# An encoder layer's tile on eight cores: LRU channels, output projection and norm placed inside the attention blocks

## The chip, the cores and the metric

The kernel runs on all 8 cores of one Trainium2 chip. Each core works alone on its own share of the batch: four prompt sequences of 2048 frames and four short decode groups of 16 frames. The metric is the time on the device of the slowest core, in microseconds. The program is the same on each core, and the cores exchange nothing.

## The reference, cut to what matters

One layer, applied to a prompt batch (32 x 2048 x 1024) and a decode batch (32 x 16 x 1024):

```
xn   = rms_norm(x) ; proj = xn @ w_in                       # 1024 -> 2560
u, g, q, k, v = split(proj)                                  # 512 columns each
uc   = causal_conv(u, width 4)
r, i = sigmoid(uc @ w_a + b_a), sigmoid(uc @ w_x + b_x)      # 8 diagonal blocks of 64 x 64
a    = exp(8 * r * log_sigmoid(lambda)) ; b = sqrt(1 - a*a) * (i * uc)
h_t  = a_t * h_(t-1) + b_t                                   # scan over time
y_lru = gelu(g) * h
y_att = softmax(q k^T / 8 + rel_bias) v                      # own chunk of 64 and 8 chunks before it
x    = x + concat(rms_norm(y_lru), rms_norm(y_att)) @ w_out
xn   = rms_norm(x)
x    = x + (silu(xn @ w_gate) * (xn @ w_up)) @ w_down        # d_ff = 2816
y    = rms_norm(x)
```

The returned states are the last three rows before the convolution, the last h, and the last 512 rows of k and v.

## The kernel before, in words

**Tiles.** A core walks through 16 prompt tiles of 512 tokens (four per sequence, numbered t = 0 to 3) and then one decode tile of 64 tokens. `run_tile` writes all instructions of a tile. Within a prompt tile the tokens form four blocks of 128, numbered b or m, and the LRU width forms four channel groups of 128, numbered c.

**Order of work.** Nothing is planned at run time. Every call of `P.op` or `P.dma` appends an instruction to the list of one engine, and each engine works through its list strictly in that order. `P._deps` adds waits on semaphores from the buffers that an instruction reads and writes. So the order of the calls in `run_tile` is the order on each engine's queue, SP's and POOL's DMA issues included.

**Stages of a prompt tile.**
- In-projection (L695): 16 output groups for u, g, q, k. After the eighth, channels 0 and 1 go through `lru_front`, `lru_chainA` and `lru_sqrt`. Then v (L728), and in a sequence's last tile k in row form also, with stores of k and v.
- `lru_front(c)`: the convolution on DVE (L576, L580), a bf16 copy on ScalarE (L592), two gate matmuls on TensorE (L596, L599) into two PSUM banks. In a last tile POOL also issues the prompt_conv store and then clears the edge of upre (L591), which waits for that store.
- `lru_chainA(c)`: ScalarE squares g (L608), POOL forms the gelu's argument (L610, L612), ScalarE does tanh, tanh, exp, exp, tanh (L614 to L622), DVE two products (L623, L625). `lru_sqrt(c)` is one ScalarE square root (L631), for which another table is loaded; the next exponential (L838) needs the old table again.
- `lru_chainB(c)`: DVE product (L638), scan (L641) and the product with the gate into actT (L654), which waits for the v projection as the last reader of actT; POOL squares the result (L657). In a last tile POOL issues the prompt_lru store, which reads the scan's buffer T4. T4 is shared by channels c and c + 2.
- `lru_ssl(c)`: four one-column matmuls that sum those squares (L663). `lru_finish`: DVE reduces the sums of all four channels (L669), POOL takes the powers (L672 to L678), giving one factor per token, RL, and its inverse.
- Attention block m: ten units for t >= 1 (two groups of four heads, five key blocks; fewer for t = 0). `qk` is the scores (L825), for three of five with bias matmuls (L834), and the exponential on ScalarE (L838). `pv_` is the product with v (L848). Scores run two units ahead of values. After the last unit of a head group, DVE normalises it (L760, L763).
- `finish_blocks`: ScalarE squares each block's output (L772), POOL turns the sums into factors (L778 to L784), DVE scales to bf16 (L790), TensorE transposes (L796), and ScalarE or DVE copies into actT (L800, L802).
- Output projection: for each block 16 matmuls of 512 columns (L1003) and two residual additions on DVE, scaled by RL (L1008).
- n2, by `norm_transpose`: ScalarE squares a block of X (L520), POOL two operations (L509, L512), DVE scales (L524), TensorE transposes eight times (L530), ScalarE (even b) or DVE (odd b) copies into actT (L536, L539).
- FFN: gate and up (L1025 and after), down (L1048), the final norm, the store; the next tile's first norm runs beside the down projection.

**Order around attention.** Before the change the four blocks run as two pairs. The pair (2, 3) begins with front, chainA and sqrt of channels 2 and 3. Each block m is preceded by chainB(m) and followed by ssl(m). After block 3 come lru_finish, finish_blocks of all four, the four projections, and the four n2.

**Weights.** A ring of six slots is filled by SP in the order of use; `consumed` lets the next loads be issued. PSUM banks psA are taken in rotation by `nextA`, scores use two banks psS, values two banks psO; the sums of L663 lie in psO[1].

Of the kernel before, what the change touches and what calls it, by code (L numbers as in the profile page):

```python
# [9 lines left out]
ALU = mybir.AluOpType  # L10
# [15 lines left out]
B_OUT = [6, 7]  # L26
# [131 lines left out]
def build(NSEQ, SEQ, NS, DSEQ=16, dbg=None):  # L158
# [42 lines left out]
    with ExitStack() as es:  # L201
# [339 lines left out]
        def run_tile(T):  # L541
# [262 lines left out]

            if kind == "p":
# [48 lines left out]
                for pr in range(2):  # L854
                    ms = (2 * pr, 2 * pr + 1)
                    if pr == 1:
                        for m in ms:
                            lru_front(m)
                        for m in ms:
                            lru_chainA(m)  # L860
                        for m in ms:
                            lru_sqrt(m)
                    for m in ms:
                        lru_chainB(m)
                        um = [(i, u) for i, u in enumerate(units) if u[0] == m]
                        n = len(um)
                        for x in range(min(2, n)):
                            qk(um[x][1], um[x][0])
                        for x in range(n):
                            pv_(um[x][1], um[x][0])  # L870
                            if x + 2 < n:
                                qk(um[x + 2][1], um[x + 2][0])
                        lru_ssl(m)
                lru_finish()
                finish_blocks([0, 1, 2, 3], 128)
            else:
# [116 lines left out]
                finish_blocks([0], 64)  # L993

            if dbg is not None and dbg.endswith("_att"):
                P.mute = True
            for b in range(nb):
                a0, a1 = nextA(), nextA()
                for k in range(8):
                    sl = cur_slot[B_OUT[k // 4]]  # L1000
                    wv = wring[:, sl, :].rearrange("p (k c) -> p k c", k=4)
                    for half, a in enumerate((a0, a1)):
                        P.op("pe", lambda e, a=a, k=k, wv=wv, b=b, half=half: e.matmul(  # L1003
                            psA[a][0:nr, :], lhsT=actT[:, k, b * 128:b * 128 + nr],
                            rhs=wv[:, k % 4, half * 512:(half + 1) * 512], start=(k == 0), stop=(k == 7)),
                            reads=[ring_b[sl], actT_b[b]], writes=[psA_b[a]], signal=(k == 7))
# [5 lines left out]
            for blk in B_OUT:  # L1012
                consumed(T, blk)
# [156 lines left out]
```

How the kernel before makes its waits and increments, by code:

```python
    def _deps(self, eng, reads, writes, skip=None):  # L69
        deps = {}
        for b in reads:
            for k, v in b.w.items():
                deps[k] = max(deps.get(k, 0), v)
        for b in writes:
            for k, v in b.w.items():
                deps[k] = max(deps.get(k, 0), v)
            for k, v in b.r.items():
                deps[k] = max(deps.get(k, 0), v)
        pek = self._key(self.sem["pe"])
        for k, v in deps.items():
            if eng == "pe" and k == pek:
                continue
            if skip is not None and k == skip[0] and v < skip[1]:
                continue
            if self.waited[eng].get(k, 0) >= v:
                continue
            self.waited[eng][k] = v
            sem = self.semid[k]
            self.streams[eng].append(lambda e, s=sem, vv=v: e.wait_ge(s, vv))
# [10 lines left out]
    def op(self, eng, fn, reads=(), writes=(), signal=True):  # L100
# [5 lines left out]
        sem = self.sem[eng]  # L106
        k = self._key(sem)
        if signal:
            self.cnt[eng] += 1
            v = self.cnt[eng]
            self.streams[eng].append(lambda e, f=fn, s=sem: f(e).then_inc(s, 1))
        else:
            v = self.cnt[eng] + 1
# [21 lines left out]
    def wait_all(self, eng, chans):  # L135
        for ch in chans:
            if ch.count:
                k = self._key(ch.sem)
                if self.waited[eng].get(k, 0) < ch.count:
                    self.waited[eng][k] = ch.count
                    self.streams[eng].append(lambda e, s=ch.sem, v=ch.count: e.wait_ge(s, v))
```

The softmax here doesn't subtract the row's maximum and nothing guards it: scores larger than these inputs give would overflow.

## Time and profile before

| what | value |
|---|---|
| time of the slowest core, median of 2 runs | 5214.27 us (5212.59 to 5215.94) |
| the profiled execution's own time | 5230.91 us |
| its span, slowest core (core 0) | 5229.3 us |
| spans of the eight cores | 5109.3 to 5229.3 us |
| mean granted clock of TensorE, core 0 | 0.856 |
| busy: TensorE, weight load, DVE, ScalarE, POOL | 66%, 34%, 30%, 31%, 11% |
| the chain that ended last | PE 58%, ACT 10%, DMA 8%, issue 7%, DVE 5% |
| matmuls of the FFN, gate and up (L1025) | 5984, 1269.2 us busy |
| matmuls of the output projection (L1003) | 1040, 256.9 us busy |

The page's names are PE for TensorE, PEld for its weight loads, DVE for VectorE, ACT for ScalarE, POOL for GpSimd, SP for the queue of the loads. A busy share is an average over stages; the rows further down come from single tiles, in microseconds from the span's start. A row of the timeline merges equal neighbouring instructions, so its x says how many. The bracket at its end is the engine's idle time just before and what ended it.

### The profile page before, as it was taken

The numbers are of one execution on the slowest core, as the hardware profiler recorded it, in microseconds if no ns is written. First come the engines' busy times: TensorE is split into PE (matmuls) and PEld (weight loads), VectorE is DVE, ScalarE is ACT, GpSimd is POOL, SyncE is SP. The second block draws the span as 40 slices with busy tenths as digits, with TensorE's granted clock in tenths as the row PEclk, the third lists the DMA queues.
The fourth block names the chain that finished last, engine by engine and source line by source line (L and its number), as shares of the span: only waits on it lengthen the run. The fifth ranks groups of instructions, "written<-read, shape, count | busy, mean of one in ns | idle before, by whom it ended". The sixth has DMA issues, their size and how long they took to land.

```text
span 5229.3 us, 61011 instructions; the slowest of 8 cores (5109.3 to 5229.3 us)
## 1 busy us (share of the span) xinstructions
PE 3462.1 (66%) x20644; PEld 1762.5 (34%) x20644; DVE 1555.0 (30%) x2345; ACT 1636.1 (31%) x2764; POOL 560.6 (11%) x1069
## 2 busy tenths in 40 slices
PE   0004878777496969695787878675969686867414
PEld 0002334333343434342333434333434343433203
DVE  0112333332233333332333333332333333323111
ACT  0224242422314151523232333324141525132012
POOL 0001010101101010101110111111010101011020
PEclk9998888988797979897897979897979898988756
DMA  3883232426233323327242414153232323262684
GB/s 94 254 276 137 101 137 89 149 81 135 63 118 120 144 94 110 117 105 153 73 165 81 157 65 173 60 144 75 98 140 106 121 105 129 108 140 73 92 69 152
DMA packets 154518, 628.30 MB, mean 120 GB/s; under 512 B 31448, under 2 KB 56032, under 8 KB 100456
## 3 DMA queue, kind: packets, MB, share of 16 engines
q1 hardware_dynamic: 136616, 556.17, 34.2%
q0 software_dynamic: 17600, 68.24, 4.3%
q8 instruction: 173, 2.83, 0.3%
q14 instruction: 129, 1.06, 0.1%
HBM read 556.11 MB, written 70.86 MB: 120 GB/s over the span
## 4 chain that ended last, share of the span: by engine, by line
PE 58%; ACT 10%; DMA 8%; issue 7%; DVE 5%; POOL 2%; SPq 2%; another core or an unknown queue 0%; ACTq 0%; DVEq 0%; POOLq 0%
PE psA L1025 24%; PE psA L1048 12%; PE psA L695 7%; PE psA L1003 5%; DMA prompt_conv<-upre 3%; ACT pT L838 3%; PE psS L825 2%; DMA wring<-wsc 2%; PE psO L848 2%; SPq L126 2%; PE psA L728 2%; PE psA L530 2%; PE psS L834 2%; DVE big L580 1%; DVE xsb L524 1%
## 5 line engine op out<-in xcount | busy, mean ns | idle before, releaser
L1025 PE MATMUL psA<-actT,wring 128*128 128x512 bf16 (+1 forms) x5984 | 1269.2, 376 | 20.4 <-DVE actT L539 15.1
L1025 PEld LDWEIGHTS psA<-actT,wring 128*128 128x128 bf16 x5984 | 572.7, 100 | 713.3 <-issue 72.0
L695 PE MATMUL psA<-actT,wring 128*128 128x512 bf16 (+1 forms) x2176 | 506.3, 396 | 316.5 <-DMA wring<-wsc 111.1
L1048 PE MATMUL psA<-wring,big 128*128 128x512 bf16 (+1 forms) x2860 | 637.5, 380 | 23.3 <-DVE X L1059 20.3
L1029 ACT ACTIVATE scrF<-psA 128x512 f32<-128x512 f32 (+1 forms) x374 | 215.1, 575 | 1110.6 <-PE psA L1025 1103.7
L530 PE MATMUL psA<-ident,xsb 128*128 128x128 bf16 (+1 forms) x1040 | 101.5, 257 | 645.2 <-DVE xsb L524 645.1
L1031 DVE SCALAR_TENSOR_TENSOR scrF<-scrF,psA 128x512 f32<-128x512 f32 (+1 forms) x374 | 246.9, 660 | 718.0 <-ACT scrF L1029 711.2
L695 PEld LDWEIGHTS psA<-actT,wring 128*128 128x128 bf16 x2176 | 213.6, 104 | 604.4 <-issue 404.2
L848 PE MATMUL psO<-vext,pT 128*128 128x65 bf16 x2240 | 184.5, 211 | 326.1 <-ACT pT L838 319.0
L1048 PEld LDWEIGHTS psA<-wring,big 128*128 128x128 bf16 (+1 forms) x2860 | 277.8, 98 | 359.9 <-issue 40.7
L838 ACT ACTIVATE pT<-psS 128x512 bf16<-128x512 f32 x560 | 326.3, 596 | 212.9 <-PE psS L834 139.8
L530 PEld LDWEIGHTS psA<-ident,xsb 128*128 128x128 bf16 (+1 forms) x1040 | 81.4, 115 | 678.8 <-issue 664.9
L509 POOL TENSOR_SCALAR st<-st 128x1 f32<-128x1 f32 (+1 forms) x195 | 36.7, 188 | 2369.9 <-ACT xsb L520 1838.6
L825 PE MATMUL psS<-qT,kT 128*128 128x128 bf16 x2240 | 270.7, 258 | 0.0
L1035 DVE SCALAR_TENSOR_TENSOR big<-scrF,psA 128x512 bf16<-128x512 f32 (+1 forms) x374 | 246.8, 660 | 79.7 <-PE psA L1025 75.4
L848 PEld LDWEIGHTS psO<-vext,pT 128*128 128x128 bf16 x2240 | 128.4, 108 | 388.2 <-issue 377.7
L1003 PE MATMUL psA<-wring,actT 128*128 128x512 bf16 (+1 forms) x1040 | 256.9, 413 | 0.6 <-ACT actT L800 0.6
L536 ACT ACTIVATE actT<-psA 128x1024 bf16<-128x1024 bf16 (+1 forms) x66 | 66.7, 1010 | 525.9 <-PE psA L530 525.9
L825 PEld LDWEIGHTS psS<-qT,kT 128*128 128x128 bf16 x2240 | 178.6, 117 | 12.6 <-issue 8.9
L728 PE MATMUL psA<-wring,actT 128*128 128x512 bf16 (+1 forms) x656 | 154.4, 396 | 24.3 <-ACT scrF L744 24.3
L1064 ACT ACTIVATE xsb<-X 128x1024 bf16<-128x1024 f32 (+1 forms) x65 | 68.7, 1056 | 319.9 <-DVE X L1059 319.9
L834 PE MATMUL psS<-biasT,ident 128*128 128x128 bf16 x1376 | 166.4, 256 | 0.0
(136 smaller groups left out, 3161.1 us busy)
## 6 DMA issues: line engine op xcount, KB each, us to landing
wring<-wsc SPq DMA_DIRECT2D x396, 1024.0 KB, 5.6
xin<-x_prompt SPq DMA_DIRECT2D x64, 512.0 KB, 7.4
X<-x_prompt SPq DMA_DIRECT2D x16, 2048.0 KB, 10.8
y_prompt<-X POOLq DMA_DIRECT2D x64, 512.0 KB, 3.0
wsc<-wring POOLq DMA_DIRECT2D x24, 1024.0 KB, 10.2
wring<-w_in SPq DMA_DIRECT2D x6, 2048.0 KB, 16.2
wring<-w_gate SPq DMA_DIRECT2D x11, 1024.0 KB, 11.7
wring<-w_up SPq DMA_DIRECT2D x11, 1024.0 KB, 8.6
```

The lines of the kernel that those rows point to most:

```text
L530: P.op("pe", lambda e, k=k: e.transpose(out=pv[:, k, 0:nr], in_=xsb[0:nr, q, k * 128:(k + 1) * 128], identity=ident[0:nr, 0:nr]), reads=[x ...
L695: P.op("pe", lambda e, a=a, wv=wv, m=m, k=k: e.matmul(psA[a][:, TS], lhsT=wv[:, m % 4, k, :], rhs=actT[:, k, TS], start=(k == 0), stop=(k ...
L728: P.op("pe", lambda e, a=a, wv=wv, b=b, k=k: e.matmul(psA[a][0:nr, :], lhsT=actT[:, k, b * 128:b * 128 + nr], rhs=wv[:, k, :], start=(k == ...
L825: P.op("pe", lambda e, j=j, hp=hp, h=h: e.matmul(sv[:, j, :], lhsT=kT[:, hp, kcol:kcol + 128], rhs=qT[:, h, m * 128:(m + 1) * 128], start= ...
L834: P.op("pe", lambda e, j=j, h=h: e.matmul(sv[:, j, :], lhsT=ident[:], rhs=biasT[:, kbi, h, :], start=False, stop=(j == 3), skip_group_chec ...
L838: P.op("act", lambda e: e.activation(out=pT[:, sP, :], in_=psS[sS][:], func=AF.Exp, scale=0.125), reads=[psS_b[sS]], writes=[pT_b[sP]])
L848: P.op("pe", lambda e, j=j, h=h: e.matmul(ov[:, j, :], lhsT=pT[:, sP, j * 128:(j + 1) * 128], rhs=vext[:, ablk, h, 0:65], start=(fst and j ...
L1003: P.op("pe", lambda e, a=a, k=k, wv=wv, b=b, half=half: e.matmul(psA[a][0:nr, :], lhsT=actT[:, k, b * 128:b * 128 + nr], rhs=wv[:, k % 4, ...
L1025: P.op("pe", lambda e, a=a, k=k, wv=wv, gu=gu, f=f: e.matmul(psA[a][:, TS], lhsT=wv[:, (f % 2) * 2 + gu, k, :], rhs=actT[:, k, TS], start= ...
L1031: P.op("dve", lambda e, ag=ag, tq=tq: e.scalar_tensor_tensor(out=scrF[:, 2 + tq, TS], in0=scrF[:, tq, TS], scalar=1.0, in1=psA[ag][:, TS], ...
L1035: P.op("dve", lambda e, au=au, tq=tq, f=f: e.scalar_tensor_tensor(out=hTv(f)[:, TS], in0=scrF[:, 2 + tq, TS], scalar=0.5, in1=psA[au][:, T ...
L1048: P.op("pe", lambda e, a=a, kf=kf, wv=wv, b=b, half=half: e.matmul(psA[a][0:nr, :], lhsT=hTv(kf)[:, b * 128:b * 128 + nr], rhs=wv[:, kf % ...
```

## The change

The instructions stay the same; their order in `run_tile` changes, for prompt tiles.
- The output projection of one block becomes a function `outproj(b)`, the norm after it `n2(b)`, and one block's attention `att(m, hooks)`. A hook numbered x is called after the values of unit x and the scores of unit x + 2.
- chainB(0), chainB(1), front(2) and front(3) now all come ahead of block 0. chainA(2) follows block 0, chainA(3) and both square roots follow block 1.
- Inside block 3, hooks hold ssl(3) with lru_finish, finish_blocks of 0 to 2, the projections of blocks 0, 1, 2 and their n2. After block 3 come finish_blocks, projection and n2 of block 3 alone.
- The decode tile calls outproj(0) and n2(0) at the place where they were.

```diff
+            def outproj(b):
+                a0, a1 = nextA(), nextA()
+                for k in range(8):
...
+                            reads=[ring_b[sl], actT_b[b]], writes=[psA_b[a]], signal=(k == 7))
+                for half, a in enumerate((a0, a1)):
+                    P.op("dve", lambda e, a=a, half=half: e.scalar_tensor_tensor(
+                        out=X[0:nr, b, half * 512:(half + 1) * 512], in0=psA[a][0:nr, :],
...
+                if b == nb - 1:
+                    for blk in B_OUT:
+                        consumed(T, blk)
+
+            def n2(b):
+                norm_transpose(T, b, X[0:nr, b, :], X_b[b], SS2, R2, "n2")
...
-                for pr in range(2):
-                    ms = (2 * pr, 2 * pr + 1)
-                    if pr == 1:
-                        for m in ms:
-                            lru_front(m)
-                        for m in ms:
-                            lru_chainA(m)
-                        for m in ms:
-                            lru_sqrt(m)
-                    for m in ms:
-                        lru_chainB(m)
-                        um = [(i, u) for i, u in enumerate(units) if u[0] == m]
-                        n = len(um)
-                        for x in range(min(2, n)):
-                            qk(um[x][1], um[x][0])
-                        for x in range(n):
-                            pv_(um[x][1], um[x][0])
-                            if x + 2 < n:
-                                qk(um[x + 2][1], um[x + 2][0])
-                        lru_ssl(m)
-                lru_finish()
-                finish_blocks([0, 1, 2, 3], 128)
+                def att(m, hooks=None):
+                    hooks = dict(hooks or {})
+                    um = [(i, u) for i, u in enumerate(units) if u[0] == m]
+                    n = len(um)
+                    for x in range(min(2, n)):
+                        qk(um[x][1], um[x][0])
+                    for x in range(n):
+                        pv_(um[x][1], um[x][0])
+                        if x + 2 < n:
+                            qk(um[x + 2][1], um[x + 2][0])
+                        if x in hooks:
+                            hooks.pop(x)()
+                    for x in sorted(hooks):
+                        hooks[x]()
+
+                lru_chainB(0)
+                lru_chainB(1)
+                lru_front(2)
+                lru_front(3)
+                att(0)
+                lru_ssl(0)
+                lru_chainA(2)
+                att(1)
+                lru_ssl(1)
+                lru_chainA(3)
+                lru_sqrt(2)
+                lru_sqrt(3)
+                lru_chainB(2)
+                att(2)
+                lru_ssl(2)
+                lru_chainB(3)
+
+                def h_a():
+                    lru_ssl(3)
+                    lru_finish()
+
+                def h_b():
+                    finish_blocks([0, 1, 2], 128)
+
+                def h_c():
+                    outproj(0)
+
+                def h_d():
+                    outproj(1)
+                    n2(0)
+
+                def h_e():
+                    outproj(2)
+                    n2(1)
+
+                def h_f():
+                    n2(2)
+                att(3, {1: h_a, 3: h_b, 4: h_c, 5: h_d, 6: h_e, 7: h_f})
+                finish_blocks([3], 128)
+                outproj(3)
+                n2(3)
             else:
...
                 finish_blocks([0], 64)
+                outproj(0)
+                n2(0)
...
-            for b in range(nb):
-                a0, a1 = nextA(), nextA()
...
-            for blk in B_OUT:
-                consumed(T, blk)
...
-            for b in range(nb):
-                norm_transpose(T, b, X[0:nr, b, :], X_b[b], SS2, R2, "n2")
```

## Rows read from the trace of the kernel before

**Rows 1.** Stretches: length, busy us (instructions) of each engine, granted clock, DMA.

```profile
1913.40:1966.60 53.20, 30.25 (x224) 18.56 (x225) 16.49 (x28) 15.80 (x30) 8.12 (x16) 0.72 0.10 41
1913.40:1924.80 11.40, 8.93 (x112) 7.59 (x112) 3.58 (x7) 7.50 (x15) 1.23 (x2) 0.72 0.01 2
2186.70:2196.50 9.80, 6.77 (x112) 5.26 (x110) 3.53 (x7) 7.54 (x16) 1.23 (x2) 0.99 0.01 2
2196.50:2204.80 8.30, 1.87 (x17) 1.57 (x18) 2.27 (x6) 1.53 (x6) 3.63 (x6) 0.50 0.00 1
2204.80:2219.60 14.80, 14.80 (x66) 6.37 (x63) 5.01 (x8) 1.57 (x3) 0.75 (x2) 0.94 0.01 1
2219.60:2236.90 17.30, 3.67 (x33) 2.80 (x33) 5.63 (x8) 5.15 (x8) 2.23 (x6) 0.62 0.33 122
```

**Rows 2.** Timeline: start, us, engine, line, operation; attention blocks 0 to 2.

```profile
2136.84 0.39 PE L825 MATMUL psS<-qT,kT 128*128 128x128 bf16 x4
2137.11 0.69 DVE L654 SCALAR_TENSOR_TENSOR actT<-big 128x512 bf16<-128x512 f32 x1 [15.21 <-PE psA L728]
...
2139.01 1.08 ACT L838 ACTIVATE pT<-psS 128x512 bf16<-128x512 f32 x2
...
2147.78 0.68 DVE L638 TENSOR_TENSOR big<-big 128x512 f32<-128x512 f32 x1
...
2148.91 1.08 ACT L838 ACTIVATE pT<-psS 128x512 bf16<-128x512 f32 x2 [2.31 <-PE psS L834]
...
2150.02 0.69 DVE L654 SCALAR_TENSOR_TENSOR actT<-big 128x512 bf16<-128x512 f32 x1 [0.17 <-DVE big L641]
...
2156.35 0.60 ACT L838 ACTIVATE pT<-psS 128x512 bf16<-128x512 f32 x1 [0.21 <-PE psS L834]
...
2158.11 0.54 DVE L576 TENSOR_SCALAR big<-upre,cst 128x512 f32<-128x512 f32 x1
...
2165.95 0.63 PE L825 MATMUL psS<-qT,kT 128*128 128x128 bf16 x4
```

**Rows 3.** Timeline of ScalarE: second chainA, the table load for the roots, block 2.

```profile
2168.70 0.61 ACT L608 ACTIVATE big<-gbuf 128x512 f32<-128x512 f32 x1
...
2172.61 1.28 ACT L631 ACT_TABLE_LOAD   x1
...
2176.36 1.08 ACT L838 ACTIVATE pT<-psS 128x512 bf16<-128x512 f32 x2
```

**Rows 4.** Timeline of a sequence's last tile, and the landing of the prompt_lru stores.

```profile
2452.20 0.54 POOL L126 DMA_DIRECT2D prompt_lru<-big  x1
...
2452.42 1.09 ACT L838 ACTIVATE pT<-psS 128x512 bf16<-128x512 f32 x2
...
2488.45 0.63 ACT L622 ACTIVATE big<-big 128x512 f32<-128x512 f32 x1 [4.65 <-POOL big L612]
...
DMA to landing us min/median/max: 7.0/8.0/17.2
```

**Rows 5.** Timeline of attention block 3 and of the norm behind it.

```profile
2189.50 1.04 POOL L657 TENSOR_TENSOR big<-actT 128x512 bf16<-128x512 bf16 x1 [0.75 <-PE psS L834]
...
2195.95 0.61 ACT L772 ACTIVATE yab<-ya 128x512 bf16<-128x512 f32 x1
...
2199.36 0.20 POOL L778 TENSOR_SCALAR st<-st 128x4 f32<-128x4 f32 x1
...
2201.23 0.88 DVE L790 TENSOR_SCALAR yab<-ya,st 128x512 bf16<-128x512 f32 x2 [4.49 <-POOL st L784]
```

**Rows 6.** Timeline from the last residual addition through n2.

```profile
2219.52 1.61 DVE L1008 SCALAR_TENSOR_TENSOR X<-psA,st,X 128x512 f32<-128x512 f32 x2 [1.85 <-PE psA L1003]
...
2221.93 0.61 PE L530 MATMUL psA<-ident,xsb 128*128 128x128 bf16 x8 [2.31 <-DVE xsb L524]
...
2231.64 1.05 ACT L520 ACTIVATE xsb<-X 128x1024 bf16<-128x1024 f32 x1
...
2234.96 1.01 PE L530 MATMUL psA<-ident,xsb 128*128 128x128 bf16 x8 [4.39 <-DVE xsb L524]
```

More of the change, by code:

```diff
@@ L993, in run_tile @@
                 finish_blocks([0], 64)
+                outproj(0)
+                n2(0)
             if dbg is not None and dbg.endswith("_att"):
                 P.mute = True
-            for b in range(nb):
-                a0, a1 = nextA(), nextA()
[L999 to L1006, printed above, removed]
-                for half, a in enumerate((a0, a1)):
-                    P.op("dve", lambda e, a=a, b=b, half=half: e.scalar_tensor_tensor(
-                        out=X[0:nr, b, half * 512:(half + 1) * 512], in0=psA[a][0:nr, :],
-                        scalar=st[0:nr, RL + b:RL + b + 1], in1=X[0:nr, b, half * 512:(half + 1) * 512],
-                        op0=ALU.mult, op1=ALU.add), reads=[psA_b[a], stb("rl")], writes=[X_b[b]])
-            for blk in B_OUT:
-                consumed(T, blk)
             if dbg is not None and dbg.endswith("_out"):
                 P.mute = True
-            for b in range(nb):
-                norm_transpose(T, b, X[0:nr, b, :], X_b[b], SS2, R2, "n2")
             for f in range(NF):
```

8 lines of the change are left out of this document (added).

## The prediction

> **What bounds the kernel now.** I read the chain of waits first, then the stretches of one steady tile, then the order of instructions in it. TensorE sets the pace nearly everywhere, so only its idle time before the FFN can be won. In that part of the tile it is busy for 9.80, then 1.87 of 8.30, then 14.80, then 3.67 of 17.30 us: last attention block, attention norm, output projection, n2 [rows 1]. The first of these rows holds 6.77 us of work. From the last block's first score matmul to the FFN it is 9.80 + 8.30 + 14.80 + 17.30 = 50.2 us; another tile, which entered with TensorE at the lower clock, took 53.2 [rows 1]. The other hole lies between attention blocks 1 and 2: two convolutions, two gate chains, two square roots, with ScalarE's exponentials stopped from 2156.95 to 2176.36, 19.4 us [rows 2, 3]. Both holes recur in each of the 16 prompt tiles. What the reader should look for is not how long each hole is but which chain of engines fills it, because TensorE executes its instructions in the order written: a matmul that waits holds up all behind it.
>
> **Front, channels 2 and 3 (same instructions, new place).** TensorE work, DVE work, table loads and DMAs are unchanged in number; what changes is what stands in front of what.
> The first chainB cannot finish before the v projection has been read: its last DVE operation starts at 2137.11. chainB(1), earlier hidden under attention block 0, now comes next on DVE: from 2147.78 to the end of the operation at 2150.02 (+0.69) it takes 2.93. So it ends near 2140.65. Then the convolutions, copies and gate matmuls of 2 and 3: from 2158.11 to the next score matmul at 2165.95, 7.84 [rows 2]. The gate matmuls stand ahead of block 0 in TensorE's stream, so its first score matmul moves from 2136.84 to 2148.5: **+11.65**. Nothing covers this, since the projection is over. Two biased score groups at half clock add 0.2 before the first exponential (2.17 after them now, 2139.01). Block 0 now starts cold; a block that did took 11.40 instead of 9.80 [rows 1], and I take 1.2 of the 1.6. Together +13.05.
> chainA(2) now sits between the exponentials of blocks 0 and 1, where ScalarE already idles 2.31 [rows 2]. One chain takes 2172.61 − 2168.70 = 3.9 [rows 3], so it costs 1.6.
> Between blocks 1 and 2, chainA(3), both square roots and their loads remain: 3.9, then 2176.36 − 2172.61 = 3.75, together 7.65, against 19.4: **−11.76** [rows 2, 3].
> Front sum: 13.05 + 1.6 − 11.76 = **+2.9 us a tile**.
> In the four tiles that end a sequence, the convolution of channel 2 reuses the buffer that the prompt_lru store of channel 0 reads. That store is issued on POOL at 2452.20 and such stores land after 7.0 to 17.2, median 8.0. So DVE, with everything behind it, waits to 2460.2; the first exponential comes at 2460.2 + 7.84 + 2.4 = 2470.4 instead of 2452.42: +18.0. In return the 4.65 that chainA waited for POOL, itself held by the prompt_conv store, is covered by block 0 [rows 4]: 18.0 − 4.65 − 11.76 + 1.6 = +3.2. I count 2.9 there too; a landing of 17.2 would cost 9 more in a tile.
>
> **Last block, with the hooks.** No instruction goes. I follow TensorE's stream from the block's first score matmul; every term is time on TensorE's path.
> (1) Scores and values until hook b: 5.5. The sum of squares of channel 3 waits for POOL's square, which ends at 2189.50 + 1.04, 3.85 after the block's start [rows 5], where TensorE would have needed it after 2.6; then 1.5 of matmuls.
> (2) Hook b, finish_blocks of 0 to 2: exponential 5 ends at 6.3; three squares at 0.61 each give 8.15; from the POOL operation to DVE's scaling 2201.23 − 2199.36 = 1.87; from there four blocks took 3.5 to the projection (2204.80), three about 3.0 [rows 1, 5]. Done at 13.3: 7.8.
> (3) The next value and score pair, 0.6; outproj(0) cold, 5.4. Three of four projections run at 1.85 + 1.61 = 3.46 each [rows 6], leaving 14.80 − 10.4 = 4.4 for the first; one wholly at half clock would take 6.9. Here 5 us of idleness precede, and I take 5.4 between them.
> (4) Pair 0.4, outproj(1) 3.5.
> (5) n2(0). Its scaling stands on DVE behind both residual additions of outproj(1): 1.61 + 0.75 + 0.3 of hand-overs, 2.65 idle, then 0.45 of transposes: 3.1. The square on ScalarE and two POOL operations hide under outproj(1); the scaling does not.
> (6) Pair 0.6, outproj(2) 3.5, n2(1) likewise 3.1, pair 0.6.
> (7) n2(2) at hook f has no projection above it: exponential 9 first (0.6), then square to transposes 2234.96 − 2231.64 = 3.3, hand-over 0.2, transposes 0.8 [rows 6]: 4.9.
> (8) Last two value groups 0.3. finish_blocks([3]): normalising 1.0, square 0.8, 1.87 on POOL, 1.6 for transposes and copy: 5.3.
> (9) outproj(3) cold again, 5.4.
> (10) n2(3): additions 1.8, then square to the FFN's first matmul 2236.92 − 2231.64, which the stretch ends on: 5.3; 7.1.
> Sum: 5.5 + 7.8 + 6.0 + 3.9 + 3.1 + 7.8 + 4.9 + 5.6 + 5.4 + 7.1 = **57.1**, against 50.2: +6.9. Against 53.2, with 0.6 more for a cold start, +4.5. I take **+5.7**.
> The work that the interleaving hides is small (block 3's waits for exponentials, 9.80 − 6.77 = 3.0, of which about half). What it adds is one more round trip for the norm (hook b and the tail where one stood) and a second cold start.
> At nothing I cost: the ring loads, which SP still issues after the last projection, now 7 instead of 17 us before the FFN, but the FFN's first four blocks lie in the ring; PSUM banks, as each bank's reader is done before its turn; and the sample tile, whose order stays.
>
> **Sum.** 16 × (2.9 + 5.7) = +138 us on the profiled execution's own 5230.9: 5369. The median of the runs is 16.6 lower, so **5352**, +2.6%. A measurement of this kernel tells about 2% from no change: below 5110 or above 5319.
>
> **A rule for the change.** The rows show regimes side by side: TensorE nearly idle in one stretch and solid in the next [rows 1]. The Trainium skill, "Perfetto Trace Analysis", section Optimization Strategy, says that where the most-contended engine changes over time, interleaving the regimes may help. By that rule the time would fall; it is the first rival below. It leaves out that the interleaved pieces share one in-order stream.
>
> **Rivals.**
> *The interleaving pays.* If hooks b to f hid their chains, TensorE would need its busy time in the four stretches, 6.77 + 1.87 + 14.80 + 3.67 = 27.1, plus the tail that nothing can cover, 5.3 + 5.3 + 1.8 = 12.4: 39.5, −10.7; with the front's +2.9, −7.8 × 16 = −125, **5089**. It decides if in each hook TensorE meets its input ready, that is if it waits under 1 us at n2(0). For it: DVE and POOL are idle most of the time. Against: no matmul stands between a hook's producer and its transposes. 0.09.
> *Warmer than I take it.* TensorE stays at its upper level through the hooks (projections 3.5, not 5.4, twice, −3.8) and the table load ahead of block 0 runs during the wait (−1.3): +3.5 a tile, +56, **5270**. For it: transposes after 2.31 idle still ran at the upper level (0.61 for eight). 0.21.
> *Colder.* Transposes after 4.39 idle ran at 1.2 GHz (1.01 for eight) [rows 6]; the waits of 2.65 lie between the two. If outproj(1) and (2) ran at that level too, +1.9 each at least: +3.8 × 16 = +61, **5413**. The Trainium skill, "TensorE: Matmul & The Clock Gate", section Loop structure matters more than you think, calls a nest that waits between matmuls the bad one. 0.12.
> *Nothing moves*, as when the instructions end up waiting for the same last producers: 5214. 0.03.
> My forecast, 0.55: from +5 a tile (5294) to +12 (5406), by the 50.2 and 53.2 bases, the cold block's 0 to 1.6, and late stores.
>
> **Numbers.** Of the forecast's 0.55 I put 0.13 below 5319. Faster 0.09; same 0.13 + 0.21 + 0.03 = 0.37; slower 0.42 + 0.12 = 0.54. The range 5230 to 5420 leaves out the paying case, the unmoved one and the far end of the cold one.
>
> **What would show it.** In the changed profile: the block 0 start about 11.7 us after the v projection's last matmul, behind the second gate matmul; the exponentials' gap between blocks 1 and 2 near 7.7; TensorE idle about 5 us before hook b's first transpose, 2.6 before those of n2(0) and n2(1), 4 before n2(2); 57 us from the last block's first score to the FFN. I am wrong if that stretch is under 50 us, or block 0 starts within 5 us of the projection.

## The result

The changed kernel takes 5358.61 us (median of 11 runs, 5332.68 to 5808.13) beside 5233.0 us for the kernel before on the same chip (10 runs). In some executions of any of these kernels the cores of one die, or of both, show a lower granted clock and take longer; all ratios, and the cores whose rows are read here, are from executions or dies without that. The ratio is 1.0245, 95% interval 1.0216 to 1.0274: slower by 2.45%. The forecast was 5352 us and +2.6%.

The two profiled executions, 5352.26 and 5230.91 us, are 121.3 us apart. From TensorE's timeline of the slowest core of each I read, for each of the 16 prompt tiles, the *front* (end of the v projection to block 3's first score matmul) and the *tail* (from there to the FFN's first matmul). Mean of 16 tiles, us:

| kernel | front | tail | sum |
|---|---|---|---|
| before | 49.61 | 51.82 | 101.44 |
| changed | 53.29 | 56.21 | 109.50 |
| difference | +3.68 | +4.39 | +8.07 |

16 × 8.07 = 129 us: the two stretches that were changed hold the whole loss and 8 us more. Of these 8, 7 were won ahead of the first tile's front, whose v projection ends at 476.96 instead of 483.98 us. The changed kernel's slowest core is core 2; on its core 0 the means are 52.73 and 56.39.

One thing did not stay the same. The attention norm's three POOL operations now run for blocks 0 to 2 and once more for block 3, so POOL has 1117 instructions instead of 1069, three more in each prompt tile. DVE (2345) and ScalarE (2764) have as many as before.

**The front after.** The timeline of one tile of the changed kernel (start, us, engine, line, operation), from the end of the v projection to the first values of block 0:

```profile
1901.45 0.69 DVE L654 SCALAR_TENSOR_TENSOR actT<-big 128x512 bf16<-128x512 f32 x1 [14.01 <-PE psA L728]
...
1902.35 1.29 POOL L657 TENSOR_TENSOR big<-actT 128x512 bf16<-128x512 bf16 x1 [14.59 <-DVE actT L654]
1902.85 1.87 DVE L641 TENSOR_TENSOR_SCAN big<-big,hprev 128x512 f32<-128x512 f32 x1
...
1906.16 3.05 DVE L580 SCALAR_TENSOR_TENSOR big<-upre,cst,big 128x512 f32<-128x512 f32 x3
...
1909.78 2.46 DVE L580 SCALAR_TENSOR_TENSOR big<-upre,cst,big 128x512 f32<-128x512 f32 x3
1910.08 0.59 PE L596 MATMUL psA<-ucb,gw 128*128 128x512 bf16 x1 [9.09 <-ACT ucb L592]
...
1913.11 0.59 PE L596 MATMUL psA<-ucb,gw 128*128 128x512 bf16 x1 [2.01 <-ACT ucb L592]
1913.49 0.63 PE L599 MATMUL psA<-ucb,gw 128*128 128x512 bf16 x1
1913.91 0.63 PE L847 MATMUL psS<-qT,kT 128*128 128x128 bf16 x4
```

This answers to [rows 2]: the first score matmul stood directly behind the projection and now stands behind the second pair of gate matmuls. TensorE waits 9.09 and 2.01 us for the copies of the two convolutions. In twelve of the 16 tiles block 0 starts 12.56 to 12.92 us behind the projection's end; before, it started 0.16 ahead of it, since neighbouring matmuls overlap. ScalarE's timeline between the exponentials of blocks 1 and 2 answers to [rows 3]; one gate chain is left there, the two square roots, and two table loads:

```profile
1937.43 0.62 ACT L608 ACTIVATE big<-gbuf 128x512 f32<-128x512 f32 x1
...
1941.35 1.28 ACT L631 ACT_TABLE_LOAD   x1
...
1945.11 1.09 ACT L860 ACTIVATE pT<-psS 128x512 bf16<-128x512 f32 x2
```

**The tail after.** TensorE and the instructions that hold it, from block 3's first score matmul to the FFN of the same tile:

```profile
1955.15 0.38 PE L847 MATMUL psS<-qT,kT 128*128 128x128 bf16 x4
...
1959.15 0.24 PE L663 MATMUL psO<-ones,big 128*128 128x1 bf16 x4 [0.77 <-POOL big L657]
...
1966.65 1.01 PE L796 MATMUL psA<-ident,yab 128*128 128x128 bf16 x8 [5.07 <-DVE yab L790]
...
1970.25 5.31 PE L811 MATMUL psA<-wring,actT 128*128 128x512 bf16 x15 [0.22 <-issue]
...
1975.75 3.62 PE L811 MATMUL psA<-wring,actT 128*128 128x512 bf16 x16
...
1981.67 0.61 PE L530 MATMUL psA<-ident,xsb 128*128 128x128 bf16 x8 [2.30 <-DVE xsb L524]
1982.91 3.40 PE L811 MATMUL psA<-wring,actT 128*128 128x512 bf16 x15
...
1988.61 0.61 PE L530 MATMUL psA<-ident,xsb 128*128 128x128 bf16 x8 [2.30 <-DVE xsb L524]
...
1993.82 1.01 PE L530 MATMUL psA<-ident,xsb 128*128 128x128 bf16 x8 [4.02 <-DVE xsb L524]
...
1999.21 0.58 PE L796 MATMUL psA<-ident,yab 128*128 128x128 bf16 x4 [3.94 <-DVE yab L790]
...
2000.85 5.37 PE L811 MATMUL psA<-wring,actT 128*128 128x512 bf16 x15 [1.06 <-DVE actT L802]
...
2011.19 1.01 PE L530 MATMUL psA<-ident,xsb 128*128 128x128 bf16 x8 [4.97 <-DVE xsb L524]
...
2013.15 1.44 PE L1064 MATMUL psA<-actT,wring 128*128 128x512 bf16 x3 [0.94 <-DVE actT L539]
```

What to see: seven waits in brackets in front of transposes or projections, 5.07, 2.30, 2.30, 4.02, 3.94, 1.06 and 4.97 us, each for a link of a chain (residual addition on DVE, square on ScalarE, factor on POOL, scaling on DVE). At the two waits of 2.30 the square and the factor were done earlier, under the projection; what was missing was DVE's scaling, which stands behind the residual additions of that same projection. Two of the four projections run at the lower of TensorE's two levels (1.2 and 2.4 GHz) for more than half of their matmuls (5.31 and 5.37, granted clock 0.62, against 3.62 and 3.40, clock 1.00); in the prediction's reading of before, one did. The same stretch in the view by stretches, for this tile (the columns are those of [rows 1]):

```profile
1955.10:2013.10 58.00, 30.58 (x221) 17.97 (x224) 16.59 (x28) 15.92 (x30) 8.61 (x19) 0.69 0.09 37
```

Against the 53.20 of [rows 1]: TensorE has the same work, and busy time grew by 0.33 us of the 4.8. The x221 says that three of its 224 matmuls are missing from the trace; at the 0.43 us between weight loads of a cold projection that is 1.3 us at most, so at least 3 of the 4.8 are idle time.

Which waits grew is seen in TensorE's groups over the whole run, the kernel before first in each pair (busy, mean ns | idle before it and what ended it):

```profile
L796 PE MATMUL psA<-ident,yab 128*128 128x128 bf16 x260 | 32.7, 304 | 108.4 <-DVE yab L790 108.4
L796 PE MATMUL psA<-ident,yab 128*128 128x128 bf16 x260 | 35.2, 300 | 167.7 <-DVE yab L790 167.7
L530 PE MATMUL psA<-ident,xsb 128*128 128x128 bf16 (+1 forms) x1040 | 101.5, 257 | 645.2 <-DVE xsb L524 645.1
L530 PE MATMUL psA<-ident,xsb 128*128 128x128 bf16 (+1 forms) x1040 | 92.9, 242 | 645.1 <-DVE xsb L524 645.0
```

The waits ahead of the norms' transposes (L530) are as long in total as before: the hooks moved those of n2 and hid nothing of them. What was added in the tail stands mostly ahead of the attention norm's transposes (L796), 59.3 us or 3.7 a tile, because that norm's chain now runs twice.

### The profile page after: what moved, and what is told of

Same layout as the page of the kernel before. It is cut to its first block, busy times and chain, and to the rows that moved or that the text cites. A ratio compares the mean times of both kernels' runs of the same rounds, so it can differ in the third digit from the quotient of the medians.

```text
span 5350.7 us, 60623 instructions; the slowest of 8 cores (5251.3 to 5350.7 us)
## 1 busy us (share of the span) xinstructions
PE 3473.1 (65%) x20360; PEld 1782.2 (33%) x20644; DVE 1574.0 (29%) x2345; ACT 1636.6 (31%) x2764; POOL 572.6 (11%) x1117
## 3 DMA queue, kind: packets, MB, share of 16 engines
q14 instruction: 130, 1.06, 0.1%
## 4 chain that ended last, share of the span: by engine, by line
PE 57%; ACT 10%; DMA 7%; DVE 7%; issue 7%; POOL 2%; SPq 2%; another core or an unknown queue 1%; DVEq 0%; ACTq 0%; POOLq 0%
PE psA L1064 24%; PE psA L1087 11%; PE psA L695 7%; PE psA L811 5%; PE psS L847 2%; DMA prompt_conv<-upre 2%; PE psA L728 2%; ACT pT L860 2%; PE psO L870 2%; SPq L126 2%; DMA wring<-wsc 2%; PE psS L856 2%; PE psA L530 1%; DVE big L580 1%; DVE xsb L524 1%
## 5 line engine op out<-in xcount | busy, mean ns | idle before, releaser
L1064 PE MATMUL psA<-actT,wring 128*128 128x512 bf16 (+1 forms) x5872 | 1267.4, 377 | 25.2 <-DVE actT L539 15.1
L530 PE MATMUL psA<-ident,xsb 128*128 128x128 bf16 (+1 forms) x1040 | 92.9, 242 | 645.1 <-DVE xsb L524 645.0
L530 PEld LDWEIGHTS psA<-ident,xsb 128*128 128x128 bf16 (+1 forms) x1040 | 74.7, 108 | 685.5 <-issue 671.6
L811 PE MATMUL psA<-wring,actT 128*128 128x512 bf16 (+1 forms) x992 | 277.5, 441 | 20.6 <-DVE actT L802 15.4
L847 PE MATMUL psS<-qT,kT 128*128 128x128 bf16 x2240 | 283.7, 267 | 0.2 <-issue 0.2
L870 PEld LDWEIGHTS psO<-vext,pT 128*128 128x128 bf16 x2240 | 142.6, 114 | 255.9 <-issue 246.6
L596 PE MATMUL psA<-ucb,gw 128*128 128x512 bf16 (+1 forms) x50 | 23.4, 468 | 278.1 <-ACT ucb L592 274.6
L816 DVE SCALAR_TENSOR_TENSOR X<-psA,st,X 128x512 f32<-128x512 f32 (+1 forms) x130 | 97.6, 751 | 291.8 <-PE psA L811 284.9
L856 PE MATMUL psS<-biasT,ident 128*128 128x128 bf16 x1376 | 177.7, 268 | 0.0
## 6 DMA issues: line engine op xcount, KB each, us to landing
X<-x_prompt SPq DMA_DIRECT2D x16, 2048.0 KB, 11.2
```

The source lines that it names most:

```text
L530: P.op("pe", lambda e, k=k: e.transpose(out=pv[:, k, 0:nr], in_=xsb[0:nr, q, k * 128:(k + 1) * 128], identity=ident[0:nr, 0:nr]), reads=[x ...
L811: P.op("pe", lambda e, a=a, k=k, wv=wv, half=half: e.matmul(psA[a][0:nr, :], lhsT=actT[:, k, b * 128:b * 128 + nr], rhs=wv[:, k % 4, half ...
L847: P.op("pe", lambda e, j=j, hp=hp, h=h: e.matmul(sv[:, j, :], lhsT=kT[:, hp, kcol:kcol + 128], rhs=qT[:, h, m * 128:(m + 1) * 128], start= ...
L856: P.op("pe", lambda e, j=j, h=h: e.matmul(sv[:, j, :], lhsT=ident[:], rhs=biasT[:, kbi, h, :], start=False, stop=(j == 3), skip_group_chec ...
L870: P.op("pe", lambda e, j=j, h=h: e.matmul(ov[:, j, :], lhsT=pT[:, sP, j * 128:(j + 1) * 128], rhs=vext[:, ablk, h, 0:65], start=(fst and j ...
L1064: P.op("pe", lambda e, a=a, k=k, wv=wv, gu=gu, f=f: e.matmul(psA[a][:, TS], lhsT=wv[:, (f % 2) * 2 + gu, k, :], rhs=actT[:, k, TS], start= ...
```

## Experiments

All ratios are to the kernel before on the same chip. Theory: two mechanisms add up, the gate matmuls in front of block 0, and chains that stand directly ahead of their reader in TensorE's stream. The expectations were worked out from a front difference of 3.1 us where the rows give 3.7. The rivals are in the expectations.

**1 and 2. Each half alone.** e1_front_only keeps the changed front and puts the tail back; e2_hooks_only the reverse.

```
e1:  att(3); lru_ssl(3); lru_finish(); finish_blocks([0, 1, 2, 3], 128)
     outproj(0..3); n2(0..3)
e2:  lru_chainB(0); att(0); lru_ssl(0); lru_chainB(1); att(1); lru_ssl(1)
     lru_front(2); lru_front(3); lru_chainA(2); lru_chainA(3); ...
```

> The early fronts and the split chains alone; block 3, attention norm, projection and n2 in the old order. Theory (the two parts add): +3.1 us in each of 16 tiles, as the trace of the changed kernel has it between v projection and block 3, so +49 us, ratio to before 1.009. Rival (the split of the chains gains by itself and the whole loss is in the hooks): a ratio of 0.98 to 1.00, since the exponentials' gap between blocks 1 and 2 falls by 11.8 us a tile.

> The hooks in block 3 alone; fronts and chains of channels 2 and 3 in the old place. Theory (the two parts add): +4.4 us a tile, +70 us, ratio 1.0135. Rival (block 3 is slow only because it now starts with TensorE colder or later): under 1.005, and the stretch from block 3 to the FFN back at 52 us.

Measured: 1.0109 (1.0068 to 1.0150) and 1.0105 (1.0068 to 1.0141). By tile, front/tail: e1 52.54/51.69, e2 49.15/56.37. Each half moves its own stretch and leaves the other within 0.5 us of where it was. Both lose about 1%; the sum of 2.1% is a little under the 2.45% of both together, within the intervals. The trace of e2 has all its matmuls and splits the tail's growth of 4.5 us: TensorE's busy time in it rose from 28.89 to 30.16, its idle time from 22.93 to 26.22. Ahead of the attention norm's transposes it rose from 6.54 to 10.28, ahead of n2's from 12.78 to 13.18, and elsewhere it fell by 0.9 in sum.

**3. Gates of channels 2 and 3 behind block 0.** Their copies on ScalarE and their matmuls follow lru_ssl(0); only the two convolutions stay in front.

```
-lru_front(2); lru_front(3); att(0); lru_ssl(0)
+lru_conv(2);  lru_conv(3);  att(0); lru_ssl(0); lru_gates(2); lru_gates(3)
```

> The changed kernel with ScalarE's copies and TensorE's gate matmuls of channels 2 and 3 behind block 0; their convolutions stay on DVE ahead of it. Theory (what costs in front of block 0 is the place of copies and gates in the queues of ScalarE and TensorE, not DVE's work): block 0 starts within 0.5 us of the v projection instead of 12.8 after it; about 12 us less in a tile that is not a sequence's last, some 5 less in a last one, where DVE still waits for the prompt_lru store: -164 us against the changed kernel, ratio to before 0.992. Rival (DVE is the limit there: with two convolutions and a chainB queued it normalises block 0 too late, and the wait moves into block 1): at most 4 us less a tile, ratio above 1.01.

Measured: 0.9976 (0.9943 to 1.0010). Block 0's first score follows the projection at once and the front of the middle tiles of a sequence is 41 to 43 us, under the 49 to 50 of the kernel before. The mean is still 45.65, because the last tiles take 58 to 67: DVE's convolution of channel 2 waits for a store, and block 0's normalisation stands behind it on DVE. DVE's timeline in such a tile:

```profile
2447.21 0.55 DVE L576 TENSOR_SCALAR big<-upre,cst 128x512 f32<-128x512 f32 x1 [10.16 <-DMA prompt_lru<-big]
```

So the front's loss was the place of the gates, not the interleaving as such; with them late, the changed kernel is level with the one before in spite of its tail of 56.07. The 0.992 that I expected needed 10 us a tile; 7.8 came: the last tiles gave the 5 expected and the middle ones 10.8, but the first tiles of a sequence 3.8 instead of 12.

**4. The matmuls late, the copies early.** As 3, with ScalarE's two copies left in front of the exponentials.

```
 def lru_conv(c):   ... + ScalarE's copy to ucb
 def lru_gates(c):  the two matmuls alone
```

> The changed kernel, with only the gate matmuls of channels 2 and 3 behind attention block 0; the two convolutions and the two copies on ScalarE that feed these matmuls stay ahead of block 0's exponentials. Theory 'both streams': block 0's delay sits in TensorE's stream and in ScalarE's as well. The first score matmul starts with the end of the projection, but the first exponential waits for the copies, which wait for DVE's convolutions, so only 2 to 3 us a tile come back: front 51, ratio to the kernel before about 1.016. Rival 'TensorE's order alone': all of the 12 us come back as in the kernel in which the copies went too (front 43 in the steady tiles): ratio about 0.997.

Measured: 1.0195 (1.0123 to 1.0267), front 52.92, sum 109.15 against 109.50. The score matmul starts at once, the exponential does not. ScalarE's timeline in one tile (projection ended at 1895.8):

```profile
1907.18 0.63 ACT L592 ACTIVATE ucb<-big 128x512 bf16<-128x512 f32 x1 [2.39 <-DVE big L580]
1907.83 1.28 ACT L867 ACT_TABLE_LOAD   x1
1909.12 1.09 ACT L867 ACTIVATE pT<-psS 128x512 bf16<-128x512 f32 x2
...
1919.64 0.69 ACT L621 ACTIVATE big<-psA,cst 128x512 f32<-128x512 f32 x1 [1.45 <-PE psO L670]
```

The first exponential starts 13.3 us behind the projection, as the copies let it (15.4 in the same tile of the changed kernel), and of the 2.1 won the gate chain gives 1.45 back, waiting for TensorE, which reaches the gate matmuls only now. The rival (TensorE's order alone) falls; my own 2 to 3 us fell too, to 0.4. An instruction that waits must be late in every stream that carries it.

**5. n2's transposes one hook later.** Square and scaling stay in their hook; the transposes follow the next projection.

```
 h_d: outproj(1); n2a(0)        # scale only
-h_e: outproj(2); n2(1)
+h_e: outproj(2); n2b(0); n2a(1)   # transpose 0, scale 1
```

> The changed kernel with the transposes and copies of n2(0), n2(1), n2(2) each one hook later, behind the next projection; squares, factors and scalings stay. Theory (a hook costs because TensorE stands at its own round trip): the waits of 2.3, 2.3 and 4.0 us ahead of those transposes go, 8.6 us a tile, -138 us against the changed kernel, ratio to before 0.998. Rival (one in-order stream has other late producers that take over, DVE's additions or ScalarE's copies): less than half of that, ratio above 1.01.

Measured: 1.0088 (1.0031 to 1.0146), tail 50.83 against 56.21: −5.4 a tile, where I had expected more. One wait went, the next did not. The kernel's timeline around the transposes of blocks 0 and 1:

```profile
1962.11 0.61 PE L538 MATMUL psA<-ident,xsb 128*128 128x128 bf16 x8
...
1962.87 1.02 ACT L544 ACTIVATE actT<-psA 128x1024 bf16<-128x1024 bf16 x1 [3.36 <-PE psO L886]
1963.79 1.05 ACT L524 ACTIVATE xsb<-X 128x1024 bf16<-128x1024 f32 x1
...
1967.12 1.01 PE L538 MATMUL psA<-ident,xsb 128*128 128x128 bf16 x8 [3.83 <-DVE xsb L528]
```

Block 0's transposes have no wait; but ScalarE now copies block 0 (L544) before it squares block 1 (L524, 1963.79), and block 1's transposes wait 3.83.

**6. Squares ahead of copies.** As 5, with n2a(k+1) issued before n2b(k).

> The kernel with the n2 transposes one hook later, with the square and scaling of the next block issued ahead of the copy of the transposed one. Theory: in that kernel TensorE waited 3.8 us at the second block's transposes because ScalarE's and DVE's copies of the first stood ahead of the square of the second; with the order turned this wait falls to about 1, so 3 us a tile against it (tail 50.8 to 48), ratio to the kernel before 0.998 to 1.001 against its 1.009. Rival: the wait follows the residual additions on DVE, behind which square and scaling stand in either order; then nothing moves (tail 50.8, 1.009).

Measured: 1.0009 (0.9979 to 1.0039), the same as the kernel before; tail 49.57. The wait at the second block:

```profile
1947.97 1.06 ACT L524 ACTIVATE xsb<-X 128x1024 bf16<-128x1024 f32 x1
1948.27 0.61 PE L538 MATMUL psA<-ident,xsb 128*128 128x128 bf16 x8 [1.28 <-DVE xsb L528]
```

3.83 became 1.28, as expected; the tile gained 1.3 us and not 3, since TensorE's next wait, for DVE's scaling of query block 3, grew from 4.76 in experiment 5 to 6.37; the last norm's 4.86 stayed.

**7. Another tile for the prompt_lru store.** POOL copies the last column to a small tile, from which it is stored.

```
+P.op("pool", tensor_copy(out=hl[:, c, 0:1], in_=T4[:, NTOK-1:NTOK]))
-P.dma("pool", ch_lru[c], dsth, lv(T4)[:, sg, L-1:L])
+P.dma("pool", ch_lru[c], dsth, hl[:, c, 0:1])
```

> The changed kernel, with POOL copying the last column of each channel of the scan into a small tile of its own, from which prompt_lru is stored, so that the store no longer holds the buffer that the convolutions of channels 2 and 3 write. Adds four small POOL copies in four tiles. Theory: in the four tiles that end a sequence block 0's start falls from 24 to 30 us behind the projection to about 13, as in the other twelve, 11 to 15 us in each, 44 to 60 us in all, ratio to the kernel before 1.013 to 1.016. Rival: the wait is the store's queue or POOL, not the buffer, or something else lies just behind it (the convolution's edge from prompt_conv); then under 3 us in each of the four, ratio 1.022 or above.

Measured: 1.0193 (1.0119 to 1.0268), too wide to decide, but the trace of core 0 does. On that core block 0 starts 22.38 to 29.19 us behind the projection in the changed kernel's last tiles; here 14.44, 14.44, 19.45 and 27.21. The front of these four tiles did not shrink (mean 66.01, in the changed kernel 65.35). POOL and ScalarE of such a tile:

```profile
2521.99 0.10 POOL L593 MEMSET upre<- 128x3 f32 x1 [15.24 <-DMA prompt_conv<-upre]
...
2534.06 0.63 ACT L624 ACTIVATE big<-big 128x512 f32<-128x512 f32 x1 [6.51 <-POOL big L614]
```

POOL waits for the prompt_conv store before it may clear the convolution's edge; its part of the gate chain stands behind that, ScalarE behind POOL, and the exponentials behind ScalarE. Two stores held the tile, and the first had hidden the second. The rival was right.

**8. POOL's squares later.** The squares of channels 0 and 1 follow the convolutions.

```
-lru_chainB(0); lru_chainB(1); lru_front(2); lru_front(3)
+chainB(0), chainB(1) without y2; lru_front(2); lru_front(3); lru_y2(0); lru_y2(1)
```

> The changed kernel, with POOL's squares of channels 0 and 1 issued behind the convolutions and gates of 2 and 3 instead of beside them. The scan of channel 1 took 1.87 us on DVE where it took 1.28 before, and the three convolution steps 3.05 each pair where they took 2.46. Theory: DVE runs slower while POOL works on such an operand beside it; with the square later these return to 1.28 and 2.46, and block 0 starts 1.0 to 1.3 us earlier: 16 to 20 us in all, ratio 1.020. Rival: the durations belong to the new place of the instructions (their operands, their own waits) and stay at 1.87 and 3.05; ratio 1.0245.

There is no ratio for this kernel. In its profiled execution cores 0 to 3 span 5238.3 to 5328.7 us, those of the changed kernel 5265.4 to 5350.7. On core 2, DVE's scan and the two groups of convolution steps:

```profile
1898.75 1.28 DVE L641 TENSOR_TENSOR_SCAN big<-big,hprev 128x512 f32<-128x512 f32 x1
...
1901.40 2.47 DVE L580 SCALAR_TENSOR_TENSOR big<-upre,cst,big 128x512 f32<-128x512 f32 x3
...
1904.43 2.46 DVE L580 SCALAR_TENSOR_TENSOR big<-upre,cst,big 128x512 f32<-128x512 f32 x3
```

1.87 fell to 1.28 and 3.05 to 2.47, and block 0 starts 11.33 us behind the projection in twelve tiles, against 12.56.

**9 to 12. Versions that follow the theory.** f1b_tail_only: old front; block 3 takes only the other engines' norm work and short transposes, and the projections follow the block back to back, each n2 norm one projection late. f1_reordered: the same tail, and the chains of channels 2 and 3 spread over blocks 0 and 1. f2_last_tile: also frees both stores. f3_kv_buffers: also eight buffers for the k and v stores.

```
f1b  att(3, {3: ssl(3), finish, squares and factors of 0-2, 5: scale 0, 1,
             7: transpose 0, 1, 8: scale 2})
     transpose 2; norm of 3; outproj(0); outproj(1); transpose 3; n2a(0)
     outproj(2); n2a(1); n2b(0); outproj(3); n2a(2); n2b(1); n2a(3); n2b(2); n2b(3)
f1   + chainB(0); conv(2); att(0, {5: chainB(1), 7: gates(2)}); ssl(0)
       chainA(2); att(1, {1: conv(3), 7: gates(3)}); ...
f2   + hl copy for prompt_lru; the edge's memset behind att(2)
f3   + v through scrF[0..3], k through ya[0..3]; hl copy on DVE
```

> Front as in the kernel before; new order in the tail alone: into block 3 go only work of ScalarE, DVE and POOL for the norm of query blocks 0 to 2 and short transposes (late in the block); the four projections stand behind the last block, with the attention norm of block 3, and each n2 norm one projection behind the one whose rows it needs, so that a matmul group of 3.5 us stands between every producer chain and its transposes. Theory: hooks cost because a chain of three engines stood directly ahead of its reader in TensorE's stream; with a projection between them the tail falls from 51.8 us to 35 to 40, ratio to the kernel before 0.95 to 0.965. Rival: every reordering of this kind pays for a second norm round trip and colder matmuls; the tail stays at 47 or more, ratio 0.985 or above.

> The tail of the kernel with the new tail alone, and a front in which the chains of channels 2 and 3 are spread over blocks 0 and 1: convolution of 2 right behind the first scan, gate matmuls of 2 late in block 0, convolution of 3 in block 1, gates of 3 late in block 1. Theory: the front hole closes where the gate matmuls find their input ready; front 50.3 us to 40 to 43 a tile, on top of the tail's gain: ratio 0.92 to 0.94 (8 us a tile, 2.4%, from the front). Rival: ScalarE's gate chains still stop the exponentials for as long in total as before, so the front stays at 48 or more and the ratio within 0.5% of that of the new tail alone.

> The reordered kernel, with prompt_lru stored from a small tile of its own and with the clearing of the convolution's edge columns in the last tile of a sequence moved behind attention block 2, so that neither store holds what DVE, POOL or TensorE writes next. Theory: both stores' holds stood one behind the other (freeing prompt_lru alone brought out prompt_conv's); with both gone the four last tiles lose 15 to 25 us each, 60 to 100 in all, 1.2 to 1.9% below the reordered kernel. Rival: a third wait (the k and v stores through the scratch buffer) takes their place; then under 20 us in all, ratio within 0.4% of the reordered kernel's.

> The kernel with both stores freed, with eight buffers instead of four between the k and v projections of the last tile of a sequence and their stores (v through the four of the scratch tile, k through the four of the attention output, which is idle then), and the last column for prompt_lru copied on DVE instead of POOL. In that kernel each of v and k went through two buffers in turn, ScalarE waited 17.67 and 9.14 us for stores of prompt_k to land, and block 0's exponentials stood behind it; its four last tiles still took 84 to 104 us from the v projection to the FFN where the others take 76 to 78. Theory: this was the third wait in the row and the last large one; the four tiles lose 7 to 27 us each there, 66 in all, and some 10 us each inside the projections, where TensorE waited for ScalarE's copies: 80 to 110 us, ratio to the kernel before 0.893 to 0.900. Rival: the stores themselves are the limit (all of a tile's k and v must land before block 0's output is written), so the wait moves to DVE's first normalisation; then under 25 us in all, ratio 0.911 or above.

Measured:

| kernel | ratio (interval) | front | tail |
|---|---|---|---|
| f1b | 0.951 (one run, 4990.44) | 50.39 | 36.20 |
| f1 | 0.9352 (0.9310 to 0.9394) | 45.68 | 36.42 |
| f2 | 0.9155 (0.9116 to 0.9194) | 43.76 | 36.14 |
| f3 | 0.9129 (0.9087 to 0.9171) | 41.93 | 36.41 |

f1b's figure divides that run by 5249.3, the median of four runs of the kernel before beside it, and has no interval. f1b's tail in the view by stretches:

```profile
1842.80:1880.40 37.60, 28.79 (x225) 18.11 (x224) 16.16 (x28) 15.88 (x30) 8.59 (x19) 0.77 0.14 56
```

The same work in 37.60 us instead of 58.00. A warmer TensorE is a small part of it: its busy time fell by 1.8 us, its idle time by 18.6. In f1 TensorE's timeline shows why: the first two projections run together, warm, and a norm's transposes find their input ready.

```profile
1831.71 7.07 PE L839 MATMUL psA<-wring,actT 128*128 128x512 bf16 x32
...
1842.80 0.61 PE L538 MATMUL psA<-ident,xsb 128*128 128x128 bf16 x8
...
1846.99 0.61 PE L538 MATMUL psA<-ident,xsb 128*128 128x128 bf16 x8
...
1849.57 0.61 PE L538 MATMUL psA<-ident,xsb 128*128 128x128 bf16 x8 [1.97 <-DVE xsb L528]
...
1852.13 1.01 PE L538 MATMUL psA<-ident,xsb 128*128 128x128 bf16 x8 [1.96 <-DVE xsb L528]
```

f1's front is 40.6 in the middle tiles of a sequence, as expected; its mean is higher because the last tiles take 59 to 72. f2 gained 95.7 us between the profiled executions (4898.79 to 4803.10). Of it 16 × 2.20 = 35 lies in the two stretches, and 49 in the in-projection before them. The forecast of 60 to 100 us held. Its group in f1 and then in f2 (busy, mean ns | idle before it and what ended it):

```profile
L712 PE MATMUL psA<-actT,wring 128*128 128x512 bf16 (+1 forms) x2176 | 523.8, 406 | 294.2 <-DMA wring<-wsc 112.0 <-ACT big L631 83.8 <-ACT upre L722 61.6
```

```profile
L717 PE MATMUL psA<-actT,wring 128*128 128x512 bf16 (+1 forms) x2176 | 508.7, 397 | 260.4 <-DMA wring<-wsc 117.8 <-ACT upre L727 64.9 <-ACT qT L734 43.6
```

The 83.8 us for ScalarE's gate work, which POOL had held, fell to 14.4, and part of them came back as other waits; idle time fell by 33.8 and busy time by 15.1. A third wait was there as well, as the rival said, though it did not take the gain away. ScalarE in a last tile of f2:

```profile
1233.53 0.60 ACT L766 ACTIVATE scrF<-psA 128x512 f32<-128x512 f32 x1 [17.67 <-DMA prompt_k<-scrF]
...
1243.27 0.60 ACT L766 ACTIVATE scrF<-psA 128x512 f32<-128x512 f32 x1 [9.14 <-DMA prompt_k<-scrF]
```

f3 took that away, and DVE's first normalisation now waits for the store instead (timeline of DVE, core 0 of f3):

```profile
1241.49 0.43 DVE L790 TENSOR_TENSOR ya<-psO,st 128x256 f32<-128x256 f32 x1 [14.83 <-DMA prompt_k<-ya]
```

f3's ratio lies within f2's interval: the wait moved as the rival said, and f2 and f3 can't be told apart by time. That the stores themselves are the limit is not shown: f3 puts k through ya, the very tile that this normalisation writes, and no run tried another place for k. Both beat the kernel before by over 8%.

## Why the prediction was right

**The change part by part, front.** Forecast +2.9 a tile, measured +3.68.
- Block 0's start: +11.65 forecast, +12.72 measured (12.56 + 0.16). The step was right (chainB(1), then two convolutions, two copies, gate matmuls). It was 1.1 short because DVE runs slower beside POOL's square; without that it is 11.49 (experiment 8).
- chainA(2) between blocks 0 and 1: +1.6 forecast; the exponentials stop from 1925.20 to 1928.90, 3.7 against 2.31, +1.4.
- Between blocks 1 and 2: 7.65 forecast, 7.68 measured (1937.43 to 1945.11).
- The last tiles: +3.2 forecast. The four fronts went from a mean of 63.44 to 68.16, +4.7 (to 65.35 on core 0), with DVE waiting 8.9 to 11.2 us for prompt_lru in three of them and 5.0 in the fourth. The row of one:

```profile
2511.64 0.55 DVE L576 TENSOR_SCALAR big<-upre,cst 128x512 f32<-128x512 f32 x1 [10.73 <-DMA prompt_lru<-big]
```

**Last block, with the hooks.** Its items can be laid beside the tile shown, as time since the block's first score: outproj(0) starts at 13.9 forecast, 15.1 measured (its first matmul is not in the trace, and its first weights were loaded at 14.6); outproj(2) at 26.9 and 27.8; n2(2)'s transposes end at 39.0 and 39.7; outproj(3) starts at 44.6 and 45.7; the FFN at 57.1 and 58.0. The idle times: 2.65 forecast at n2(0) and n2(1), 2.30 measured; about 4 at n2(2), 4.02; two cold projections at 5.4, 5.31 and 5.37 for the 15 of 16 matmuls that the trace has of each. The forecast named what the interleaving would add: one more round trip for the attention norm and a second cold start. Both are there: 59.3 us more ahead of L796 in the whole run, and the second 5.37.

**Two terms were mis-sized**, in opposite directions. The front's +2.9 measured +3.68, mostly by block 0's start. The hooks' +5.7 measured +4.39. The item list describes the slowest entries; the mean of 16 tails is 56.21, since first tiles of a sequence take 53.9 and some others 55.8. The base that I took implies 51.4, and the mean before is 51.82. The sum came to 138 us, against 129 in the two stretches and 121.3 between the profiled executions. That 5352 lies within 7 us of the median is partly luck: the two errors cancel in part, and beside the changed kernel the one before ran at 5233.0 and not at 5214.27, where the forecast's +2.6% would give 5371.

**The rivals.** *The interleaving pays* was to decide at n2(0): under 1 us of wait. It is 2.30, because no matmul stands between producer and transposes. Experiments 5, 6 and 9 show that this was the right point: with a projection between them the wait is gone, and with the whole tail ordered so the tail falls by 15.6 us instead of rising. The rule of the Trainium skill's page "Perfetto Trace Analysis" (Optimization Strategy), that interleaving regimes may help, holds in f1 (−6.5%) and fails in this change (+2.45%) with as many instructions on every engine; what differs is whether each wait has other matmuls ahead of it in the in-order stream. *Warmer* fell: the two projections that it wanted at the upper level, (0) and (3), ran as the forecast had them, and the table load ahead of block 0 did not run during the wait but behind the first scores, at 1915.05. *Colder* fell: outproj(1) and (2) ran at the upper level. *Nothing moves* fell.

## What to carry to other kernels

Interleaving gains nothing by moving a chain next to its reader: between the last producer and the matmul that waits for it there must be other matmuls, and the same holds in ScalarE's and DVE's streams, where a copy issued ahead of a square moved the wait on by one block. Before hoisting work in front of a stage, add up every stream that it passes through; taking the matmuls out while the copies stayed won 0.4 us of 7.6 a tile. And count how often each chain runs: splitting one norm into two groups of blocks, each directly ahead of its reader, cost 3.7 us a tile in waits. A store that reads a large working buffer is a hidden holder of it, and such holders stand one behind the other: freeing one brings out the next, so look for all before judging the first; experiment 7 won nothing in the fronts, and with both stores freed f2 gained 95.7 us.

## What the runs showed of the hardware

- **DVE beside POOL.** While POOL multiplies two bf16 operands (L657), DVE's scan of 512 f32 columns took 1.87 us instead of 1.28 and three convolution steps 3.05 instead of 2.46; POOL's own instruction took 1.29 and 1.15 against 1.04. With POOL's work moved away both returned to 1.28 and 2.47. The Trainium skill, "SBUF — State Buffer", section SBUF: two separate sides, says that the port these two engines share is locked by one of them for a whole instruction and the other fully blocks. The trace agrees in kind; in size less: a scan held from its start at 1902.85 to the end of POOL's instruction at 1903.64 would have lost 0.79 and lost 0.59. The product before it (L638), which had begun at 1902.06, ahead of POOL's instruction, kept its 0.68.
- **The clock after two short waits.** Transposes after 2.30 us idle, with a projection ahead, ran at the upper level (0.61 for eight, granted clock 1.00). In f1 those after 1.97 did too, but the next, after another 1.96 with only eight transposes between, ran at the lower (1.01, clock 0.50). A shorter wait ended colder, by what stood before it.
- **A store holds its buffer until it has landed.** DVE waited 5.0 to 11.2 us for the one-column prompt_lru stores, POOL 15.24 for prompt_conv, ScalarE 17.67 for prompt_k.
